# Feed-forward stage of a fused transformer pair: which engine does what in slabs 0 to 7 of a column group

## The chip, the cores and the metric

One core of one Trainium2 chip runs the whole program. The metric is the device time of one execution in microseconds (us); shown are the median and the extremes of three runs, and one further execution that was recorded by the profiler. Engines are called TensorE (PE in the rows), VectorE (DVE), ScalarE (ACT), GpSimd (POOL) and SyncE (SP, which here only issues transfers).

## What is computed

Two transformer blocks are applied, one after the other, to 256 tokens of width 2048 in float32. The first block has two feed-forward stages, and these are all that matters here:

```python
def _swiglu(h, w_gu, w_down):
    gate, up = jnp.split(h @ w_gu, 2, axis=-1)
    return (jax.nn.silu(gate) * up) @ w_down
```

with `w_gu` of 2048 x 11264 and `w_down` of 5632 x 2048. The second block modulates its norm with `mod = silu(c) @ w_ada + b_ada`, where `w_ada` is 2048 x 6144 per layer, two layers. It does not depend on the tokens, so the kernel computes it in small portions inside the feed-forward stages, one layer in each. The second block also needs `log_sigmoid` of 32 logits, which is done in five parts in the first feed-forward stage.

## The kernel before, in words

**Slabs.** All weights are streamed as slabs of 512 KB (128 partitions x 1024 columns of float32) through `stage`, a ring of four. A feed-forward stage has 11 column groups of 16 slabs: slabs 0 to 7 of a group make 512 columns of the gate, slabs 8 to 15 the same 512 columns of up (each slab holds two blocks of 128 rows). After the 11 groups come 88 slabs of `w_down`. The slab number within a group is `q`, the group `j`, the stage `f`; the two feed-forward stages are called stage 0 and stage 1 below.

**Precision by splitting.** TensorE reads a rounded high part and a rounded remainder of each weight. ScalarE makes the high part (`round_upto`, line 1708; semaphore `hi_done`). The remainder, weight minus high part, is made by GpSimd (`rest`, line 913; `lo_pool`) or by VectorE (`slab_lo`, line 2244; `lo_vec`). Set `by_vector` (lines 566 to 575) decides which; in the summed groups it keeps, of the slabs with odd `q` alone, those named in `BY_VECTOR` (line 85), so of (10, 15) only slab 15 counts. The remainder's end also frees the stage buffer: SyncE issues the load of slab n once slab n - 4 is released (`released`, `load`). TensorE does 8 matmuls with the high part (line 1130) and then 4 with the remainder (line 1135). The split slabs have four places of their own; a place is free when TensorE is done with the slab four before.

**Summed slabs.** In column groups 1 to 8 of each stage, gate slabs 3, 5 and 7 go another way: a product of two 2 x 2 block matrices with seven instead of eight block products. It needs sums of the slab's four column blocks of 256 (lines 2317 to 2329): `sum_slab` on VectorE computes `sums[0:2] = block0 - block1, block2` (line 2327, 512 columns, all operands of it in `stage`), then `sums[2]` (line 2328) and `sums[3]` (line 2329), all written to PSUM. The place in PSUM is the pair of banks that the up product of the group before has filled; for slab 3 it is free when VectorE has read that product (`gated(j-1)`, line 2284, semaphore `evacuated`), for slabs 5 and 7 when the sums before have been used. ScalarE copies the last three blocks as the plain high part (line 1719, `plain_hi`), waits for the sums, and copies them as the sums' high part (line 1722, `hi_done`). VectorE then makes the sums' remainder (`rest_sums`, line 2333) and GpSimd the plain remainder (`rest_plain`, line 920, after `slab_summed`). TensorE takes the plain high part (line 1159), the sums' high part (line 1163), the plain remainder (line 1166) and the sums' remainder (line 1169).

**VectorE's order.** VectorE runs one written-out list per group: for each q, at q = 3 first `gated(j-1)`; then `between`, which is `slab_lo` or `sum_slab`, the norm piece `ada` (lines 2257 to 2266) if one is placed at this slab, and `rest_sums`; then the turning of the product of the group before (`turn_act` at q = 8, 9, 11, 12 and `rest_act` at 11, 14); at q = 13 `sum_gate`, which joins the parts of the gate. The five parts of `log_sigmoid` stand at q = 1 of groups 2 to 6 of stage 0. ScalarE and GpSimd go through the slabs in the same order, each waiting in place.

**Norm pieces.** A norm piece is one load of 512 KB of `w_ada` into a ring of two (SyncE, line 819) and two multiply-adds on VectorE; every eighth adds a transpose and a sum. `ada_places` (line 91) puts 64 pieces of a layer on slabs of the column groups and 32 into the `w_down` part. SyncE issues the load of a piece right behind the load of the slab that it is placed at, once the piece two before is used.

Of the kernel before, what the change touches and what calls it, by code (L numbers as in the profile page):

```python
# [20 lines left out]
ALU = mybir.AluOpType  # L21
# [60 lines left out]
ADA_EARLY = 64  # L82
STR_SLABS, STR_GROUPS = (3, 5, 7), range(1, 9)
STR_COLS = WN // 2
BY_VECTOR = (10, 15)
TURN_ACT = {8: (0, 0), 9: (0, 1), 11: (1, 0), 12: (1, 1)}
ROUND_ACT, REST_ACT = (10, 13), (11, 14)

# [2 lines left out]
def ada_places():  # L91


    free = [i for i in range(25, GU_SLABS) if i % 16 not in (4, 6, 8, 9, 11, 12)]
    early = [free[m * len(free) // ADA_EARLY] for m in range(ADA_EARLY)]
    late = ADA_LOADS - ADA_EARLY
    return early + [GU_SLABS + 9 + m * (DOWN * DOWN_GROUPS - 24) // late for m in range(late)]
# [197 lines left out]
def build(nc, a, out, const, marks, final):  # L295

    ctx = ExitStack()
    with ctx:
# [6 lines left out]
        def sem(name):  # L305
            return ctx.enter_context(nc.semaphore(name))
# [132 lines left out]
        hi_done, lo_pool, lo_vec = sem("hi_done"), sem("lo_pool"), sem("lo_vec")  # L439
        act_hi, act_lo = sem("act_hi"), sem("act_lo")  # L440
        act_turned = sem("act_turned")
        slab_summed, plain_hi, plain_lo = sem("slab_summed"), sem("plain_hi"), sem("plain_lo")
        gate_copied, gate_summed, comb_hi, comb_ready = sem("gate_copied"), sem("gate_summed"), sem("comb_hi"), sem("comb_ready")
        ada_step, ada_load = sem("ada_step"), sem("ada_load")
        ada_turned, ada_summed, ada_folded = sem("ada_turned"), sem("ada_summed"), sem("ada_folded")
# [159 lines left out]
        def slab_split(n):  # L605

            return (lo_vec, nth_vec[n]) if n in by_vector else (lo_pool, nth_pool[n])
# [7 lines left out]
        def plain_part(n, which):  # L615

            return pws[:, nth_sum[n] % 2, which, :]

        def sums_of(n):

            up = PAIR[G_F1 if n < S_MIX else G_F2]
            return ps[:, 2 * up:2 * up + 2, :].rearrange("p b w -> p (b w)")

        def col_blocks(v):

# [1061 lines left out]
        def _(act):  # L1687
# [22 lines left out]
            def round_upto(n):  # L1710

                while cursor[0] <= min(n, len(slabs) - 1):
                    m = cursor[0]
                    if m in nth_sum:
                        k = nth_sum[m]
                        act.wait_ge(*slab_loaded(m))
                        if k > 2:
                            act.wait_ge(slab_done, summed[k - 3] + 1)
                        fn(plain_part(m, 0), stage[:, m % RING, STR_COLS:SLAB], ACT.Copy).then_inc(plain_hi, 1)
                        act.wait_ge(slab_done, before[m] + 1)  # L1720
                        act.wait_ge(slab_summed, k)
                        fn(slab_part(m, 0), sums_of(m), ACT.Copy).then_inc(hi_done, 1)
                    elif m not in plain:
                        act.wait_ge(*slab_loaded(m))
                        if before[m] is not None:
                            act.wait_ge(slab_done, before[m] + 1)
                        rounded_part(m).then_inc(hi_done, 1)
                    cursor[0] += 1
# [367 lines left out]
        def _(dve):  # L2096
# [179 lines left out]
            def ffn_vec(f, s0, g0, r):  # L2276
# [40 lines left out]
                def sum_slab(n):  # L2317


                    j, q = divmod(n - s0, 16)  # L2320
                    dve.wait_ge(*slab_loaded(n))
                    if q == STR_SLABS[0]:
                        dve.wait_ge(evacuated, g0 + j)
                    else:
                        dve.wait_ge(*slab_split(n - q + STR_SLABS[STR_SLABS.index(q) - 1]))
                    whole, sums = col_blocks(stage[:, n % RING, :]), col_blocks(sums_of(n))
                    chained(v.tensor_tensor(sums[:, 0:2, :], whole[:, 0:1, :].broadcast_to([P, 2, STR_COLS]), whole[:, 1:3, :], ALU.subtract), "sum1", n)  # L2327
                    chained(v.tensor_tensor(sums[:, 2, :], whole[:, 2, :], sums[:, 0, :], ALU.subtract), "sum2", n)
                    v.tensor_tensor(sums[:, 3, :], whole[:, 3, :], sums[:, 2, :], ALU.subtract).then_inc(slab_summed, 1)  # L2329

# [60 lines left out]
                for j in range(GU_GROUPS):  # L2391
                    for q in range(16):
                        if j > 0 and q == 3:
                            gated(j - 1)
                        between(16 * j + q)
                        if j > 0:
                            turns(j - 1, q)
                        if j in STR_GROUPS and q == 13:
                            sum_gate(j)
                        if j == 0 and q == 11:  # L2400
                            combine()
                        if j == 0 and q == 12:
                            rest_combined()
                        if (j, q) == (0, 7):
                            mean(r)
                        if (j, q) == (0, 9):
                            rstd_of(r)
                        if (f, j, q) == (0, 0, 13):
                            late_params()
                        if (f, j, q) == (0, 1, 1):  # L2410
                            dve.wait_ge(*act_out.after("cact"))
                        if f == 0 and 2 <= j < 7 and q == 1:
                            log_sigmoid(j - 2)
                for i in range(DOWN * DOWN_GROUPS):
                    if i == 3:
# [613 lines left out]
```

## Time and profile before

| | |
|---|---|
| median of three runs | 3055.74 us (3050.54 to 3060.22) |
| the profiled execution, own time | 3051.89 us |
| its span, first to last instruction | 3050.1 us |
| busy share of TensorE, VectorE, GpSimd, ScalarE | 99%, 72%, 50%, 49% |
| mean granted TensorE clock | 0.997 of full speed |

The span is what the profile's rows add up to; some 2 us of the execution lie around it. Idle time of an engine counts only where something later waits for it. TensorE's share is that of matmuls in flight, which overlap, so a stretch in which each matmul is slower looks as busy as any other.

### The profile page before, as it was taken

The page shows a single profiled execution, that of the slowest core. Times are in us where ns is not written, and L with a number is a line of the kernel's source. Part 1 is how long each engine was busy: PE and PEld are TensorE (multiplying, and loading weights), DVE is VectorE, ACT ScalarE, POOL GpSimd, SP SyncE. Part 2 cuts the span into 40 slices and gives each one's busy share as a digit, 9 for nine tenths or more (in the row PEclk, how much of TensorE's full clock was granted, in tenths as well). Part 3 has the DMA queues.
Part 4 walks back from the last instruction along what each step waited for, and adds up shares of the span by engine and source line. Part 5 has one row for each costly group of instructions (what it writes and reads, how often), then busy time and mean ns, then how long its engine had stood idle before and what let it go on. Part 6 is the DMA issues. An engine that isn't in the chain of part 4 may idle for free.

```text
span 3050.1 us, 48000 instructions
## 1 busy us (share of the span) xinstructions
PE 3007.1 (99%) x19120; PEld 2677.2 (88%) x19120; DVE 2202.8 (72%) x3446; ACT 1479.9 (49%) x1951; POOL 1537.1 (50%) x749
## 2 busy tenths in 40 slices
PE   9999999999999999999999999999999999999998
PEld 7878888888999999998887887888899998999997
DVE  4898886764324447777688888786579876789764
ACT  6444444444567555644544444444544444534454
POOL 6777865444565554585677775544550003720013
PEclk9999999999999999999999999999999999999999
DMA  7877887886777555465687887788576546565555
GB/s 221 271 243 265 267 279 259 290 288 191 218 187 180 153 167 159 146 169 201 193 278 253 265 279 256 263 289 300 175 221 184 162 148 211 179 196 180 152 183 180
DMA packets 491671, 663.43 MB, mean 218 GB/s; under 512 B 70440, under 2 KB 278040, under 8 KB 490936
## 3 DMA queue, kind: packets, MB, share of 16 engines
q1 hardware_dynamic: 485960, 655.85, 67.8%
q8 instruction: 150, 2.46, 0.4%
q0 software_dynamic: 4448, 2.94, 0.3%
q10 hardware_dynamic: 1040, 1.58, 0.2%
q14 instruction: 73, 0.60, 0.1%
HBM read 656.06 MB, written 2.11 MB: 216 GB/s over the span
## 4 chain that ended last, share of the span: by engine, by line
PE 73%; DVE 19%; DMA 3%; issue 3%; ACT 2%; POOL 1%; DVEq 0%; ACTq 0%; SPq 0%
PE ps L1130 21%; PE ps L994 20%; PE ps L1135 10%; PE ps L1000 10%; DVE ps L2301 5%; PE ps L1011 3%; DVE ps L2327 2%; DMA U<-in_w_ada 2%; DVE ps L2257 2%; DVE ps L2261 1%; DVE split_slabs L2333 1%; PE ps L1016 1%; PE ps L978 1%; DVE narrow_split_slabs L2244 1%; PE ps L1652 1%
## 5 line engine op out<-in xcount | busy, mean ns | idle before, releaser
L913 POOL TENSOR_TENSOR split_slabs<-stage,split_slabs 128x1024 fp32r<-128x1024 f32 x366 | 898.4, 2467 | 1017.2 <-ACT split_slabs L1708 1013.6
L1708 ACT ACTIVATE split_slabs<-stage 128x1024 fp32r<-128x1024 f32 x544 | 568.0, 1058 | 503.1 <-PE ps L1135 280.4
L1708 ACT ACTIVATE narrow_split_slabs<-stage 128x1024 fp32r<-128x1024 f32 (+1 forms) x437 | 457.4, 1051 | 607.4 <-PE ps L1000 454.8
L1130 PE MATMUL ps<-split_slabs,h_split 128*128 128x512 f32 x2904 | 721.5, 391 | 0.6 <-ACT split_slabs L1708 0.6
L1130 PEld LDWEIGHTS ps<-split_slabs,h_split 128*128 128x128 f32 x2904 | 543.1, 188 | 112.0 <-ACT split_slabs L1708 1.5
L994 PE MATMUL ps<-h_split,narrow_split_slabs 128*128 128x256 f32 x4928 | 621.6, 279 | 2.6 <-issue 1.9
L913 POOL TENSOR_TENSOR narrow_split_slabs<-stage,narrow_split_slabs 128x1024 fp32r<-128x1024 f32 (+1 forms) x182 | 441.2, 2434 | 315.5 <-ACT narrow_split_slabs L1708 315.2
L994 PEld LDWEIGHTS ps<-h_split,narrow_split_slabs 128*128 128x128 f32 x4928 | 587.0, 188 | 13.9 <-issue 8.7
L2244 DVE TENSOR_TENSOR split_slabs<-stage,split_slabs 128x1024 fp32r<-128x1024 f32 x178 | 259.3, 1458 | 246.3 <-ACT split_slabs L1708 245.5
L2244 DVE TENSOR_TENSOR narrow_split_slabs<-stage,narrow_split_slabs 128x1024 fp32r<-128x1024 f32 x255 | 339.8, 1336 | 125.9 <-ACT narrow_split_slabs L1708 124.8
L1135 PE MATMUL ps<-split_slabs,h_split 128*128 128x512 f32 x1452 | 389.0, 390 | 4.7 <-DVE split_slabs L2244 4.2
L1130 PE MATMUL ps<-split_slabs,act_split 128*128 128x512 f32 x1392 | 344.1, 389 | 0.0
L1000 PE MATMUL ps<-h_split,narrow_split_slabs 128*128 128x256 f32 x2464 | 331.3, 277 | 0.0
L1135 PEld LDWEIGHTS ps<-split_slabs,h_split 128*128 128x128 f32 x1452 | 271.9, 188 | 63.7 <-DVE split_slabs L2244 6.5
L1130 PEld LDWEIGHTS ps<-split_slabs,act_split 128*128 128x128 f32 x1392 | 261.2, 188 | 54.1
L1000 PEld LDWEIGHTS ps<-h_split,narrow_split_slabs 128*128 128x128 f32 x2464 | 304.0, 188 | 0.0
L2301 DVE STREAM_TRANSPOSE ps<-U 32x128 f32<-32x128 f32 x704 | 227.0, 322 | 9.7
L1135 PE MATMUL ps<-split_slabs,act_split 128*128 128x512 f32 x696 | 186.0, 389 | 0.0
L1135 PEld LDWEIGHTS ps<-split_slabs,act_split 128*128 128x128 f32 x696 | 130.6, 188 | 27.2
L2257 DVE SCALAR_TENSOR_TENSOR ps<-U,cact,ps 128x512 f32<-128x512 f32 x168 | 126.1, 751 | 37.9 <-DMA U<-in_w_ada 35.9
L920 POOL TENSOR_TENSOR plain_split<-stage,plain_split 128x768 fp32r<-128x768 f32 x48 | 88.7, 1848 | 90.2 <-DVE ps L2329 90.2
L2261 DVE SCALAR_TENSOR_TENSOR ps<-U,cact,ps 128x512 f32<-128x512 f32 x168 | 127.0, 756 | 6.0
(345 smaller groups left out, 3346.1 us busy)
## 6 DMA issues: line engine op xcount, KB each, us to landing
stage<-in_ffn_w_gu SPq DMA_DIRECT2D x352, 512.0 KB, 4.7
stage<-in_w_in SPq DMA_DIRECT2D x349, 512.0 KB, 3.8
U<-in_w_ada SPq DMA_DIRECT2D x192, 512.0 KB, 5.5
stage<-in_ffn_w_down SPq DMA_DIRECT2D x176, 512.0 KB, 5.3
stage<-in_w_out SPq DMA_DIRECT2D x96, 512.0 KB, 4.3
stage<-in_w_in SPq DMA_DIRECT2D x80, 128.0 KB, 2.9
stage<-in_w_branch_c SPq DMA_DIRECT2D x32, 192.0 KB, 3.4
stage<-in_cmp_w SPq DMA_DIRECT2D x8, 512.0 KB, 5.2
```

The lines of the kernel that those rows point to most:

```text
L913: nc.gpsimd.tensor_tensor(slab_part(n, 1, size(n)), stage[:, n % RING, 0:size(n)], slab_part(n, 0, size(n)).bitcast(F32), ALU.subtract).th ...
L920: nc.gpsimd.tensor_tensor(plain_part(n, 1), stage[:, n % RING, STR_COLS:SLAB], plain_part(n, 0).bitcast(F32), ALU.subtract).then_inc(plain ...
L994: mm(bank[:, c * S:(c + 1) * S], w[0][:, kk, at:at + P], moving(kk, i), start=first and c == 0 and kk == 0 and i == 0, stop=False)
L1000: ins = mm(bank[:, c * S:(c + 1) * S], w[1][:, kk, at:at + P], moving(kk, 0), start=False, stop=last and c == outs - 1 and kk == chunks - 1)
L1011: mm(bank[:, T * W2:(T + 1) * W2], hx[:, i, KC * k + kk, T * P:(T + 1) * P], w[0][:, kk, :], start=k + T + kk + i == 0, stop=False)
L1130: mm(ps[:, 2 * pair + T, :], stationary(kk, i)[:, T * P:(T + 1) * P], w[0][:, kk, :], start=first and kk == 0 and i == 0, stop=False)
L1135: ins = mm(ps[:, 2 * pair + T, :], stationary(kk, 0)[:, T * P:(T + 1) * P], w[1][:, kk, :], start=False, stop=last and kk == WK - 1)
L1708: return fn(slab_part(n, 0, size(n)), stage[:, n % RING, 0:size(n)], ACT.Copy)
L2244: v.tensor_tensor(slab_part(n, 1), stage[:, n % RING, :], slab_part(n, 0).bitcast(F32), ALU.subtract).then_inc(lo_vec, 1)
L2257: ins = v.scalar_tensor_tensor(total, w[:, 0, :], cact[:, 2 * k:2 * k + 1], total, ALU.mult, ALU.add)
L2261: v.scalar_tensor_tensor(sums, w[:, 1, :], cact[:, 2 * k + 1:2 * k + 2], total, ALU.mult, ALU.add).then_inc(ada_load, 1)
L2301: last = v.transpose(dst[turned_rows, :, :, rows], src[rows, :, :, turned_rows])
```

## The change

Four things are done. `BY_VECTOR` becomes (1, 10): VectorE makes the remainder of slab 1 in place of slab 15's, which goes to GpSimd. `ada_places` uses slabs 3, 5, 7, 10, 13, 14 and 15 of a group in place of 0, 1, 2, 3, 5, 7, 10, 13, 14 and 15, at the same number of pieces. The parts of `log_sigmoid` move from slab 1 to slab 14. And ScalarE copies block 0 of a summed slab to PSUM (columns of `sums[2]`, which the second subtraction writes only later), behind its plain high part, once the place is free; the first subtraction of `sum_slab` reads block 0 from there. VectorE's waits for the place in PSUM are ScalarE's now.

```diff
@@ -82,7 +82,7 @@
 ADA_EARLY = 64
 STR_SLABS, STR_GROUPS = (3, 5, 7), range(1, 9)
 STR_COLS = WN // 2
-BY_VECTOR = (10, 15)
+BY_VECTOR = (1, 10)
 TURN_ACT = {8: (0, 0), 9: (0, 1), 11: (1, 0), 12: (1, 1)}
 ROUND_ACT, REST_ACT = (10, 13), (11, 14)
 
@@ -91,7 +91,7 @@
 def ada_places():
 
 
-    free = [i for i in range(25, GU_SLABS) if i % 16 not in (4, 6, 8, 9, 11, 12)]
+    free = [i for i in range(25, GU_SLABS) if i % 16 in (3, 5, 7, 10, 13, 14, 15)]
     early = [free[m * len(free) // ADA_EARLY] for m in range(ADA_EARLY)]
     late = ADA_LOADS - ADA_EARLY
     return early + [GU_SLABS + 9 + m * (DOWN * DOWN_GROUPS - 24) // late for m in range(late)]
@@ -439,7 +439,7 @@
         hi_done, lo_pool, lo_vec = sem("hi_done"), sem("lo_pool"), sem("lo_vec")
         act_hi, act_lo = sem("act_hi"), sem("act_lo")
         act_turned = sem("act_turned")
-        slab_summed, plain_hi, plain_lo = sem("slab_summed"), sem("plain_hi"), sem("plain_lo")
+        block_copied, slab_summed, plain_hi, plain_lo = sem("block_copied"), sem("slab_summed"), sem("plain_hi"), sem("plain_lo")
         gate_copied, gate_summed, comb_hi, comb_ready = sem("gate_copied"), sem("gate_summed"), sem("comb_hi"), sem("comb_ready")
         ada_step, ada_load = sem("ada_step"), sem("ada_load")
         ada_turned, ada_summed, ada_folded = sem("ada_turned"), sem("ada_summed"), sem("ada_folded")
@@ -620,6 +620,14 @@
 
             up = PAIR[G_F1 if n < S_MIX else G_F2]
             return ps[:, 2 * up:2 * up + 2, :].rearrange("p b w -> p (b w)")
+
+        def sums_free(n):
+
+            s0, g0 = (S_F1, G_F1) if n < S_MIX else (S_F2, G_F2)
+            j, q = divmod(n - s0, 16)
+            if q == STR_SLABS[0]:
+                return evacuated, g0 + j
+            return slab_split(n - q + STR_SLABS[STR_SLABS.index(q) - 1])
 
         def col_blocks(v):
 
@@ -1717,6 +1725,8 @@
                         if k > 2:
                             act.wait_ge(slab_done, summed[k - 3] + 1)
                         fn(plain_part(m, 0), stage[:, m % RING, STR_COLS:SLAB], ACT.Copy).then_inc(plain_hi, 1)
+                        act.wait_ge(*sums_free(m))
+                        fn(col_blocks(sums_of(m))[:, 2, :], stage[:, m % RING, 0:STR_COLS], ACT.Copy).then_inc(block_copied, 1)
                         act.wait_ge(slab_done, before[m] + 1)
                         act.wait_ge(slab_summed, k)
                         fn(slab_part(m, 0), sums_of(m), ACT.Copy).then_inc(hi_done, 1)
@@ -2317,14 +2327,10 @@
                 def sum_slab(n):
 
 
-                    j, q = divmod(n - s0, 16)
                     dve.wait_ge(*slab_loaded(n))
-                    if q == STR_SLABS[0]:
-                        dve.wait_ge(evacuated, g0 + j)
-                    else:
-                        dve.wait_ge(*slab_split(n - q + STR_SLABS[STR_SLABS.index(q) - 1]))
+                    dve.wait_ge(block_copied, nth_sum[n])
                     whole, sums = col_blocks(stage[:, n % RING, :]), col_blocks(sums_of(n))
-                    chained(v.tensor_tensor(sums[:, 0:2, :], whole[:, 0:1, :].broadcast_to([P, 2, STR_COLS]), whole[:, 1:3, :], ALU.subtract), "sum1", n)
+                    chained(v.tensor_tensor(sums[:, 0:2, :], sums[:, 2:3, :].broadcast_to([P, 2, STR_COLS]), whole[:, 1:3, :], ALU.subtract), "sum1", n)
                     chained(v.tensor_tensor(sums[:, 2, :], whole[:, 2, :], sums[:, 0, :], ALU.subtract), "sum2", n)
                     v.tensor_tensor(sums[:, 3, :], whole[:, 3, :], sums[:, 2, :], ALU.subtract).then_inc(slab_summed, 1)
 
@@ -2409,7 +2415,7 @@
                             late_params()
                         if (f, j, q) == (0, 1, 1):
                             dve.wait_ge(*act_out.after("cact"))
-                        if f == 0 and 2 <= j < 7 and q == 1:
+                        if f == 0 and 2 <= j < 7 and q == 14:
                             log_sigmoid(j - 2)
                 for i in range(DOWN * DOWN_GROUPS):
                     if i == 3:
```

## Rows read from the trace of the kernel before

**Rows 1.** What TensorE waited for, stage 0's summed groups: total, times, longest (us).

```profile
PE ps L1163 <- ACT split_slabs L1722: 9.4, 7, 2.6
PE ps L1135 <- DVE split_slabs L2244: 1.7, 1, 1.7
PE ps L1169 <- DVE split_slabs L2333: 1.4, 1, 1.4
```

**Rows 2.** The same view, stage 1's summed groups.

```profile
PE ps L1163 <- ACT split_slabs L1722: 4.2, 9, 1.1
PE ps L1169 <- DVE split_slabs L2333: 2.7, 2, 1.4
PE ps L1135 <- DVE split_slabs L2244: 1.0, 1, 1.0
```

**Rows 3.** Busy time by stretch: length, engines, granted clock, DMA share and rate.

```profile
201.30:208.10 6.80, 4.24 (x23) 4.00 (x23) 6.49 (x8) 2.70 (x3) 4.18 (x2) 0.75 0.59 189
```

**Rows 4.** Timeline, TensorE, stage 1 group 3: slab 5's start, wait, slab 7's start.

```profile
1601.16 0.40 PE L1159 MATMUL ps<-plain_split,h_split 128*128 128x256 f32 x2
...
1602.40 0.98 PE L1163 MATMUL ps<-split_slabs,combined_split 128*128 128x256 f32 x6 [0.37 <-ACT split_slabs L1722]
...
1607.04 0.40 PE L1159 MATMUL ps<-plain_split,h_split 128*128 128x256 f32 x2
```

**Rows 5.** Timeline, all engines, stage 0 group 5, slabs 3 to 7.

```profile
251.49 1.23 DVE L2333 TENSOR_TENSOR split_slabs<-ps,split_slabs 128x1024 fp32r<-128x1024 f32 x1 [1.15 <-ACT split_slabs L1722]
...
252.48 2.39 POOL L913 TENSOR_TENSOR split_slabs<-stage,split_slabs 128x1024 fp32r<-128x1024 f32 x1 [0.16 <-ACT split_slabs L1708]
...
252.82 2.61 DVE L2327 TENSOR_TENSOR ps<-stage 128x512 f32<-128x512 f32 x1
...
255.46 0.43 DVE L2328 TENSOR_TENSOR ps<-stage,ps 128x256 f32<-128x256 f32 x1
...
256.45 1.03 ACT L1722 ACTIVATE split_slabs<-ps 128x1024 fp32r<-128x1024 f32 x1 [3.31 <-DVE ps L2329]
...
257.71 0.40 PE L1159 MATMUL ps<-plain_split,h_split 128*128 128x256 f32 x2
...
258.32 0.84 ACT L1719 ACTIVATE plain_split<-stage 128x768 fp32r<-128x768 f32 x1
...
259.04 2.43 DVE L2327 TENSOR_TENSOR ps<-stage 128x512 f32<-128x512 f32 x1
...
262.96 0.40 PE L1159 MATMUL ps<-plain_split,h_split 128*128 128x256 f32 x2
```

**Rows 6.** Timeline, VectorE and TensorE, from stage 0 group 3 slab 15 to group 4.

```profile
188.90 3.18 DVE L2244 TENSOR_TENSOR split_slabs<-stage,split_slabs 128x1024 fp32r<-128x1024 f32 x1
...
193.17 1.99 PE L1130 MATMUL ps<-split_slabs,h_split 128*128 128x512 f32 x8
...
193.64 0.76 DVE L2257 SCALAR_TENSOR_TENSOR ps<-U,cact,ps 128x512 f32<-128x512 f32 x1
...
195.78 2.30 DVE L2468 TENSOR_SCALAR U<-U 128x32 f32<-128x32 f32 x1
...
197.71 1.07 PE L1135 MATMUL ps<-split_slabs,h_split 128*128 128x512 f32 x4
...
200.46 1.40 DVE L2284 SCALAR_TENSOR_TENSOR U<-ps,rstd,U 128x512 f32<-128x512 f32 x2
...
204.77 1.43 PE L1163 MATMUL ps<-split_slabs,combined_split 128*128 128x256 f32 x5 [2.56 <-ACT split_slabs L1722]
```

**Rows 7.** Line 2327, first subtraction of the sums: ns shortest/median/longest, first and last start.

```profile
L2327 DVE TENSOR_TENSOR ps<-stage x48: 699/2417/2642, 60.8 to 1828.4; 128x512 f32<-128x512 f32 x48
```

**Rows 8.** VectorE's groups, stage 0: busy us, mean ns | idle before, releasers.

```profile
L2365 DVE TENSOR_TENSOR U<-U,ps 128x512 f32<-128x512 f32 x8 | 5.5, 687 | 0.3
```

**Rows 9.** ScalarE's groups, the same stretch.

```profile
L1792 ACT ACTIVATE U<-ps 128x256 f32<-128x256 f32 x8 | 3.0, 378 | 0.0
```

**Rows 10.** What SyncE's queue waited for, whole run: total, times, longest (us).

```profile
SPq L819 <- DVE ps L2261: 161.7, 103, 5.2
```

## The prediction

> **What bounds the kernel now.** TensorE is busy for 99% of the span, so only its gaps, and stretches at a low clock, can be given back. I read first what TensorE waited for, restricted to the summed column groups of both stages. There the waits are few and small: 9.4 + 1.7 + 1.4 us in stage 0 [rows 1] and 4.2 + 2.7 + 1.0 us in stage 1 [rows 2], 20.4 us in 21 waits. Sixteen are for the sums' high part (line 1163), three for the sums' remainder (line 1169) and two for a plain remainder that VectorE makes (line 1135). The rest of the kernel's gaps lie elsewhere and the change does not reach them.
>
> Each wait costs more than its idle time. Second view, stretches: from 201.3 to 208.1 us, behind the longest wait, the granted clock averages 0.75 [rows 3], that is, a quarter of 6.8 us or 1.7 us is lost to time at the lower of the two levels (1.2 instead of 2.4 GHz). There are two more such stretches in stage 0, behind the other waits of about 2 us, and none behind the short ones. Third, refilling: in stage 1 group 3 the way from the start of slab 5 to that of slab 7 takes 5.88 us with a wait of 0.37 [rows 4], and 5.25 us without one in stage 0 (257.71 to 262.96) [rows 5]; the difference less the wait is 0.26 us. So the ceiling of what the change can give is 20.4 + 3 x 1.7 + 21 x 0.26 = 31.0 us, 1.0% of the span.
>
> **Why the sums are late** has two reasons in the timelines. The first is the hold: the first subtraction runs from 252.82 to 255.43 while GpSimd's remainder runs from 252.48 to 254.87, and it ends 0.56 us behind it [rows 5]. The reader is to see that it did not run slowly but stood until GpSimd was done: the second subtraction, which has one operand in PSUM, takes 0.43 us for half the columns with no hold. From one such subtraction to the next, slab 5 to slab 7, it takes 6.22 us (252.82 to 259.04) while TensorE needs 5.25 us for the same two slabs: the sums fall behind by 1 us per step. The second reason is lateness ahead of slab 3. In stage 0, group 4, TensorE is done with the group before at 193.17 us, but VectorE comes to `gated` only at 200.46 [rows 6]: from 193.64 on there were two norm pieces (two halves of 0.76 us each, 1.5 us) and between them 3.8 us of `log_sigmoid`, most of it one 32-column instruction of 2.30 us, and TensorE then waits 2.56 us, until 204.77.
>
> **The change, part by part.**
> (a) Norm pieces and logarithms leave slabs 0 to 2. In group 4 this takes 6.8 us (193.64 to 200.46) from in front of `gated`; slab 1's remainder comes in its place, 1.23 us free and 3.18 us if held [rows 5, 6]. `gated` then starts 3.6 to 5.6 us earlier, more than the wait of 2.56 us, so that wait goes with its clock loss. The pieces that are moved take their loads with them: SyncE issues each behind the slab's own load. Pieces now stand three in a row at 13, 14 and 15 with a ring of two, so SyncE stands in front of the third load until VectorE has done the piece at 13, and the loads of the next group's slabs 0 to 3 are queued behind it. I cost this at nothing: the four stage buffers cover it. If the cover is gone, ScalarE gets slab 0 late and the wait shows at lines 1130 and 1135.
> (b) The copied block. Behind it the first subtraction reads `stage` once, like the second, which is never held. Bounds: 0.69 us, as the shortest of the 48 [rows 7] and as a 512-column instruction with one operand in PSUM [rows 8]; 2.4 us, the median now, if it is held all the same [rows 7]. I take 0.70. ScalarE's copy of 256 columns lies between 0.38 us (as many columns out of PSUM) [rows 9] and 0.84 us (three times as many out of `stage`) [rows 5]; I take 0.40. What is queued behind ScalarE's new wait is the high part of the sums and of the next slab, which waited for the sums before too; the first subtraction must now wait for ScalarE. The step from slab 5 to 7 becomes, along ScalarE: 2.71 us from the start of one sums' copy to the end of the next plain copy (256.45 to 259.16) [rows 5], 0.40 copy, 0.70 + 0.43 + 0.43 subtractions, and some 0.4 us for four handovers of 0.1 (as from 252.72 to 252.82): 5.1 us. Along VectorE the norm piece between (1.5) and the remainder (1.23) end together with that plain copy. 5.1 is under TensorE's 5.25, against 6.22 before, so lateness no longer grows within a group; the waits at slabs 5 and 7, all of stage 1's repeated ones, go. The margin is only 0.15 us, but `gated` starts early enough to lend more.
> The Trainium skill speaks against this part: "Perfetto Trace Analysis", section "Optimizing Scalar/DVE Operations", gives VectorE's access overhead as about 60 ns on SBUF and 125 ns on PSUM. By it the step would be 0.07 us longer, about 5.2 us. The trace does not bear it out: 0.687 us with a PSUM operand against 0.699 without [rows 7, 8].
> (c) Slab 15 goes to GpSimd, slab 1 to VectorE. The two waits at line 1135 (1.7 and 1.0 us) [rows 1, 2] are slab 15's: VectorE came to it late, at 188.90, and was then held to 192.08 [rows 6]. They go. But slab 1's remainder is the same kind of instruction, with the same hold, and I count the same sum as coming back there: 2.7 + 2 x 0.26 = 3.2 us.
> (d) `log_sigmoid` at slab 14: five parts, each of which can be held by up to 2.4 us per instruction while GpSimd works through slabs 8 to 15. Between nothing and about 5 us per part; VectorE saves 2 x 1.7 us per group by (b), which covers one or two holds, so I take nothing.
>
> **Sum.** 31.0 - 3.2 = 27.8 us less, against the profiled execution's 3051.9 us: 3024.1. The median of the runs is 3.8 us above that execution, so the forecast of a median is 3028 us.
>
> **Rivals.** Partial: the lateness goes but the chain does not get shorter, because the subtraction is held all the same or because ScalarE, which works in order, gives the copy late. Then stage 0's waits for line 1163 go with their clock and refilling (9.4 + 5.1 + 7 x 0.26 = 16.3 us) and the others stay: with the 3.2 us of (c), 13 us less, 3043 us. For it speaks the margin of 0.15 us; against it that no instruction of VectorE with a PSUM operand is seen held.
> No change: as the waits go, another takes their place, most likely SyncE's: it already waits 161.7 us, in 103 waits of up to 5.2 us, for the piece two before [rows 10], and bunched loads could make slabs arrive late. Within 9 us of now, 3056 us. Against it: none of the waits of [rows 1, 2] is put down to a transfer.
> Slower: slab 1's remainder. TensorE needs it 4.54 us after starting slab 0 (193.17 to 197.71) [rows 6]. VectorE now has three pieces, the logarithms and then this instruction in a row. If it ends later than that, every group waits at slab 1; if it ends as late as `gated` starts in group 4, 7.3 us after slab 0, the wait is 2.8 us, with clock and refilling 4.7 us, in 16 groups 75 us: 3056 - 31 + 75 = 3100 us. It decides from 2 us per group on, where the losses pass the 31 us. For it: holds of 2.3 and 3.18 us at just such instructions [rows 6]. Against it: VectorE has 6.8 us less to do in front of it than in group 4.
> The Trainium skill bears on this rival: "SBUF — State Buffer", section "Who interferes with whom", says that a VectorE instruction with two SBUF inputs contends with GpSimd's reads, that `tensor_scalar` in a two-port mode takes the shared pair, and that whoever issues first has it for its whole instruction. By that rule, slab 1's remainder and the logarithms move into contention while the subtraction leaves it; the trace agrees with its 2.30 and 3.18 us.
>
> **How the numbers follow.** Forecast (all waits but those of (c) go) 0.55, partial 0.25, no change 0.13, slower 0.07. A difference of 0.3%, 9 us, is about what a measurement of this kernel can tell from no change. Forecast and partial lie beyond it: faster 0.80, within 0.13, slower 0.07. The range reaches from the ceiling, 3055.7 - 31, less 6 us for the scatter of medians and for gaps that I have not counted, 3019, to the partial case with 3 us of scatter, 3046; only the last two cases lie outside.
>
> **What would show it.** Right: the first subtraction has a median of 0.7 us and is not held; ScalarE's copy takes about 0.4 us; `gated` starts within 3 us of TensorE's slab 0; lines 1163 and 1169 wait under 3 us together; no stretch of the column groups has a clock under 0.95. Wrong: line 1135 waits at slab 1, SyncE waits longer at line 819 and ScalarE for `stage`, or the subtraction stands at 2.4 us.

## The result, and the profile after

The changed kernel takes 3016.45 us (median of four runs, 3015.32 to 3022.75) against 3055.46 us for the kernel before on the same chip: ratio 0.988, 95% interval 0.986 to 0.9899. It is faster, as forecast, but 39.0 us of medians lie between the two where 27.8 were forecast, and the time falls below the range. The profiled execution takes 3015.76 us with a span of 3013.9, so the spans differ by 36.2 us.

First view, the chain of work that ended last, as shares of the span by engine: TensorE is busy for 99% of the span as before, but the chain is now its own. Before:

```profile
PE 73%; DVE 19%; DMA 3%; issue 3%; ACT 2%; POOL 1%; DVEq 0%; ACTq 0%; SPq 0%
```

After:

```profile
PE 95%; DVE 3%; ACT 1%; DMA 0%; issue 0%; POOL 0%; DVEq 0%; ACTq 0%
```

Second, busy time by stretch, after (columns as in [rows 3]): the summed groups of stage 0, the stretch of [rows 3], the summed groups of stage 1, and the end of stage 1's column groups.

```profile
58.00:450.00 392.00, 392.00 (x1966) 334.52 (x1966) 335.03 (x625) 199.86 (x239) 302.11 (x131) 1.00 0.80 276
...
201.30:208.10 6.80, 6.80 (x44) 6.12 (x43) 6.04 (x12) 3.95 (x6) 6.17 (x3) 1.00 0.81 263
...
1500.00:1890.00 390.00, 390.00 (x1938) 332.09 (x1937) 322.33 (x603) 195.81 (x231) 294.87 (x129) 1.00 0.81 278
...
1820.00:2100.00 280.00, 280.00 (x1237) 231.94 (x1236) 206.16 (x309) 120.98 (x130) 134.94 (x56) 1.00 0.80 281
```

The first and the last of these stretches in the kernel before:

```profile
58.00:450.00 392.00, 379.48 (x1876) 322.26 (x1875) 345.74 (x598) 180.44 (x204) 293.75 (x128) 0.99 0.79 263
...
1820.00:2100.00 280.00, 276.23 (x1242) 228.26 (x1241) 226.92 (x341) 123.30 (x137) 144.99 (x61) 1.00 0.81 274
```

After, TensorE has no gap at all in these stretches, at a clock of 1.00: none of the waits of [rows 1, 2] is left, and nothing has come in their place. Before, the last stretch lacked 3.77 us too: at slab 7 of group 8, a wait that [rows 2] has, and at slabs 13 and 14 of group 9, which lie outside the windows of the prediction.

Third, single lines after, which answer to [rows 7] and [rows 10]: the first subtraction (ns shortest, median, longest; first and last start),

```profile
L2333 DVE TENSOR_TENSOR ps<-ps,stage x48: 699/700/700, 62.5 to 1795.2; 128x512 f32<-128x512 f32 x48
```

The copy, the same view:

```profile
L1729 ACT ACTIVATE ps<-stage x48: 368/378/390, 62.0 to 1794.7; 128x256 f32<-128x256 f32 x48
```

SyncE's queue, whole run:

```profile
SPq L827 <- DVE ps L2271: 115.7, 70, 6.2
```

All 48 subtractions take 0.70 us, not one is held; the copy takes 0.378; SyncE's queue waits less for the pieces than before (115.7 against 161.7 us in all), though its longest wait is longer (6.2 against 5.2 us).

Fourth, the timeline of stage 0 group 4 after, which answers to [rows 6]:

```profile
184.18 2.28 DVE L2474 TENSOR_SCALAR U<-U 128x32 f32<-128x32 f32 x1
...
188.39 2.59 DVE L2254 TENSOR_TENSOR split_slabs<-stage,split_slabs 128x1024 fp32r<-128x1024 f32 x1
...
188.82 1.98 PE L1138 MATMUL ps<-split_slabs,h_split 128*128 128x512 f32 x8
...
190.90 1.40 DVE L2294 SCALAR_TENSOR_TENSOR U<-ps,rstd,U 128x512 f32<-128x512 f32 x2
...
193.35 1.07 PE L1143 MATMUL ps<-split_slabs,h_split 128*128 128x512 f32 x4
...
194.54 1.03 ACT L1732 ACTIVATE split_slabs<-ps 128x1024 fp32r<-128x1024 f32 x1 [1.82 <-DVE ps L2335]
...
197.69 0.88 PE L1171 MATMUL ps<-split_slabs,combined_split 128*128 128x256 f32 x6
...
199.35 1.03 ACT L1732 ACTIVATE split_slabs<-ps 128x1024 fp32r<-128x1024 f32 x1 [1.82 <-DVE ps L2335]
```

A logarithm and slab 1's remainder are held still (2.28 and 2.59 us), but `gated` starts 2.1 us after slab 0 (7.3 before), slab 1's remainder ends 2.4 us ahead of its need at 193.35, and the sums' high part of slab 3, ready at 195.57, lies 2.1 us ahead of TensorE's 197.69. The next one starts 4.81 us later, while TensorE needs 5.26 (the steps of the changed kernel are 4.80 us at the least and mostly under 5.26; the longest is 6.21 us, where a norm piece adds its transpose and sum).

### The profile page after: what moved, and what is told of

It reads as the page before. It is cut to its first block, busy times and chain, and to the rows that moved or that the text cites. A ratio compares the mean times of both kernels' runs of the same rounds, so it can differ in the third digit from the quotient of the medians.

```text
span 3013.9 us, 48048 instructions
## 1 busy us (share of the span) xinstructions
PE 2993.6 (99%) x19120; PEld 2672.2 (89%) x19120; DVE 2139.0 (71%) x3446; ACT 1501.6 (50%) x1999; POOL 1532.1 (51%) x749
## 4 chain that ended last, share of the span: by engine, by line
PE 95%; DVE 3%; ACT 1%; DMA 0%; issue 0%; POOL 0%; DVEq 0%; ACTq 0%
PE ps L1138 33%; PE ps L1002 20%; PE ps L1143 17%; PE ps L1008 10%; PE ps L1019 3%; PE ps L1171 2%; PE ps L1024 1%; PE ps L1167 1%; PE ps L986 1%; DVE narrow_split_slabs L2254 1%; PE ps L1660 1%; PE ps L1177 1%; PE ps L1439 1%; PE ps L1420 1%; PE ps L1174 1%; PE ps L1109 0%
```

## A yardstick for the experiments

From TensorE's first matmul with the sums at slab 3 of group 1 to that at slab 7 of group 8 the changed kernel takes 380.13 - 68.75 = 311.38 us, in both stages alike. From TensorE's timeline, before:

```profile
67.70 0.88 PE L1163 MATMUL ps<-split_slabs,combined_split 128*128 128x256 f32 x6
...
397.72 0.98 PE L1163 MATMUL ps<-split_slabs,combined_split 128*128 128x256 f32 x6 [0.48 <-ACT split_slabs L1722]
```

and after:

```profile
68.75 0.88 PE L1171 MATMUL ps<-split_slabs,combined_split 128*128 128x256 f32 x6
...
380.13 0.88 PE L1171 MATMUL ps<-split_slabs,combined_split 128*128 128x256 f32 x6
```

311.38 is seven groups of 42.98 us and 10.52 us from slab 3 to slab 7, and no kernel went below it: it is TensorE's own time. What a kernel takes over it is its loss, waits and all that they cost. The kernel before loses 330.02 - 311.38 = 18.6 us in stage 0 and 11.2 in stage 1.

The same can be done for the rest of the column groups, from that last matmul with the sums to the first matmul of `w_down`. After, it is 490.76 - 380.13 = 110.63 us, and the same in stage 1:

```profile
490.76 1.98 PE L1138 MATMUL ps<-split_slabs,act_split 128*128 128x512 f32 x8
```

Before, it is 510.07 - 397.72 = 112.35 us in stage 0, and 1948.96 - 1833.13 = 115.83 us in stage 1, that is, 1.7 and 5.2 us more:

```profile
510.07 1.98 PE L1130 MATMUL ps<-split_slabs,act_split 128*128 128x512 f32 x8
...
1833.13 0.98 PE L1163 MATMUL ps<-split_slabs,combined_split 128*128 128x256 f32 x6
...
1948.96 1.99 PE L1130 MATMUL ps<-split_slabs,act_split 128*128 128x512 f32 x8
```

So the kernel before loses 18.6 + 11.2 + 1.7 + 5.2 = 36.8 us in all, which is the difference of the spans, 36.2, but for 0.6 us. Of the other kernels, only three lose anything in these last stretches: the copied block alone 1.5 us in stage 0, `BY_VECTOR` alone 1.7 and 2.3, four copies 0.7 and 0.1.

The loss is the sharper measure: outside the column groups, profiled executions differ by several us without a cause in any wait (from the last sums to the end it was 1210.25 us in one execution of the changed kernel, 1217.25 in the one with two copies below). But each loss is that of one execution, and in the two of the changed kernel the sums of stage 0 group 4 lay 2.1 and 4.0 us ahead, so a loss of 1 us is not firm. All runs in one table, each ratio taken against the kernel before on the same chip (medians of that one 3056.48 us beside the first four rows of experiments, 3063.19 beside the next four, 3059.03 beside the last four). The intervals of many of the changed kernel's variants overlap with its own (0.986 to 0.9899 above, 0.9856 to 0.9882 in the table); there the losses tell more. The losses are those from slab 3 of group 1 to slab 7 of group 8:

| kernel | time, us | ratio to before, 95% interval | loss stage 0 | loss stage 1 |
|---|---|---|---|---|
| before | | 1 | 18.6 | 11.2 |
| before + pieces and logarithms moved | 3031.55 | 0.9925 (0.9912 to 0.9938) | 12.3 | 0 |
| before + copied block | 3028.72 | 0.9917 (0.9903 to 0.9931) | 9.7 | 0 |
| before + `BY_VECTOR` (1, 10) | 3050.77 | 0.9984 (0.9971 to 0.9996) | 23.9 | 7.9 |
| changed, old operand | 3025.07 | 0.9901 (0.9888 to 0.9915) | 8.4 | 0.4 |
| changed, `BY_VECTOR` (10, 15) | 3029.10 | 0.9887 (0.9873 to 0.9902) | 7.4 | 0 |
| changed, logarithms at slab 1 | 3021.92 | 0.9860 (0.9844 to 0.9876) | 1.1 | 0 |
| changed, pieces in old places | 3027.61 | 0.9883 (0.9869 to 0.9898) | 10.2 | 0 |
| changed, four copies | 3030.52 | 0.9891 (0.9876 to 0.9906) | 9.6 | 2.5 |
| changed, again | 3018.20 | 0.9869 (0.9856 to 0.9882) | 0 | 0 |
| before + pieces moved | 3035.01 | 0.9931 (0.9918 to 0.9945) | 15.1 | 0.3 |
| before + pieces moved + copied block | 3024.85 | 0.9895 (0.9881 to 0.9908) | 7.0 | 0 |
| changed, two copies | 3019.88 | 0.9875 (0.9861 to 0.9888) | 0 | 0 |

## The experiments: one part at a time

**Pieces and logarithms moved, nothing else.**

```diff
-    free = [i for i in range(25, GU_SLABS) if i % 16 not in (4, 6, 8, 9, 11, 12)]
+    free = [i for i in range(25, GU_SLABS) if i % 16 in (3, 5, 7, 10, 13, 14, 15)]
...
-                        if f == 0 and 2 <= j < 7 and q == 1:
+                        if f == 0 and 2 <= j < 7 and q == 14:
```

> The kernel before with the norm pieces and the logarithms moved and nothing else. By the theory that lateness ahead of slab 3 and the held subtraction are two faults that each cost their own waits: stage 0's waits for line 1163 go (9.4 us and their clock and refilling, 16.3 us in the prediction's partial case), stage 1's repeated ones stay, the first subtraction keeps its median of 2.4 us; about 3039 us. Rival 1, the parts only work together, since the sums still fall behind by 1 us per step: waits move to slabs 5 and 7, 3050 us or more. Rival 2, the moved pieces alone bring nearly all: 3022 us or less.

Ratio 0.9925, 3031.55 us: between the theory's 3039 and Rival 2's 3022, and the theory was wrong in kind. No wait for the sums is left in either stage, though the first subtraction is held as before. Its line (ns shortest, median, longest):

```profile
L2327 DVE TENSOR_TENSOR ps<-stage x48: 701/2422/2859, 62.2 to 1810.0; 128x512 f32<-128x512 f32 x48
```

What TensorE waited for in stage 0's summed groups (total, times, longest; so in all such rows below):

```profile
PE ps L1135 <- DVE split_slabs L2244: 8.9, 3, 7.7
```

The sums of stage 1 still come 6.03 us apart in most groups, against TensorE's 5.26, but the lead at slab 3 (from the end of the sums' high part to the first matmul that reads it) is now 2.2 to 3.7 us in every group, and two such steps use up 1.5. Stage 1 lost nothing at all. What stage 0 lost is new: three waits at slab 15 behind the logarithms, the longest of them in group 3. Its timeline:

```profile
189.37 7.01 POOL L913 TENSOR_TENSOR split_slabs<-stage,split_slabs 128x1024 fp32r<-128x1024 f32 x3 [3.88 <-ACT split_slabs L1708]
...
189.60 2.23 DVE L2468 TENSOR_SCALAR U<-U 128x32 f32<-128x32 f32 x1
191.86 2.27 DVE L2467 TENSOR_TENSOR U<-U 128x32 f32<-128x32 f32 x1
194.17 2.25 DVE L2468 TENSOR_SCALAR U<-U 128x32 f32<-128x32 f32 x1
196.45 1.23 DVE L2244 TENSOR_TENSOR split_slabs<-stage,split_slabs 128x1024 fp32r<-128x1024 f32 x1
...
197.74 2.08 PE L1135 MATMUL ps<-split_slabs,h_split 128*128 128x512 f32 x4 [7.70 <-DVE split_slabs L2244]
```

Three 32-column instructions of the logarithms, 0.18 us each when free, each stand nearly as long as one of GpSimd's three remainders. The wait of 7.70 us makes its group 53.51 us long, 10.5 over 42.98; behind it the granted clock averages 0.57 for 5.9 us, as the view by stretch shows:

```profile
197.70:203.60 5.90, 5.87 (x15) 4.67 (x16) 4.94 (x8) 1.31 (x2) 0.42 (x1) 0.57 0.79 274
```

**The copied block, nothing else.**

```diff
+                        act.wait_ge(*sums_free(m))
+                        fn(col_blocks(sums_of(m))[:, 2, :], stage[:, m % RING, 0:STR_COLS], ACT.Copy).then_inc(block_copied, 1)
...
-                    chained(v.tensor_tensor(sums[:, 0:2, :], whole[:, 0:1, :].broadcast_to([P, 2, STR_COLS]), whole[:, 1:3, :], ALU.subtract), "sum1", n)
+                    chained(v.tensor_tensor(sums[:, 0:2, :], sums[:, 2:3, :].broadcast_to([P, 2, STR_COLS]), whole[:, 1:3, :], ALU.subtract), "sum1", n)
```

> The kernel before with ScalarE's copy of block 0 and the first subtraction reading it, the pieces, logarithms and BY_VECTOR as before. Two faults: the first subtraction takes 0.7 us, the waits at slabs 5 and 7 of both stages go, the waits at slab 3 behind the logarithms (up to 2.56 us, three of them in stage 0 with a clock loss) stay; about 12 us less, 3043 us. Rival 2 (the pieces bring nearly all): 3050 us or more. Rival 3 (the copied block brings nearly all, as the faster sums also let VectorE come early to the next group): 3025 us or less.

Ratio 0.9917, 3028.72 us: between the first theory's 3043 and Rival 3's 3025, and nearer to Rival 3. The subtraction takes 0.70 us; the waits for the sums at slabs 5 and 7 go, and so do all of stage 1's. What TensorE still waits for in stage 0's summed groups, but for two short waits of 0.4 and 0.2 us:

```profile
PE ps L1171 <- ACT split_slabs L1732: 4.9, 3, 3.4
```

The longest is at slab 3 behind the logarithms, as expected. So either part alone gives back the whole 11.2 us of stage 1, and the two alone, 25 and 28 us, make 53, while the whole change makes 39 to 41, and the two together without the change of `BY_VECTOR` (below) 34. In stage 1 they are two cures of one fault, not cures of two.

**`BY_VECTOR` alone.**

```diff
-BY_VECTOR = (10, 15)
+BY_VECTOR = (1, 10)
```

> The kernel before with BY_VECTOR (1, 10) and nothing else. The prediction counted slab 15's two waits (3.2 us with clock and refilling) as coming back at slab 1: within 3 us of before, 3055 us, waits for line 1135 at slab 1. Rival, slab 1's remainder is in time where slab 15's was not: 3052 us, no wait for line 1135. Second rival, the prediction's slower case in small: behind the norm pieces of slabs 0 and 1 slab 1's remainder ends after TensorE wants it, 4.54 us after slab 0's start, and slab 3 later still: 3065 us or more.

Ratio 0.9984: little is gained in sum, but not for the reason that I had given. Slab 15's waits go and none comes at slab 1; instead the sums are later in stage 0, since slab 1's remainder now stands in front of `gated` together with the pieces and logarithms. TensorE's waits in stage 0's groups:

```profile
PE ps L1163 <- ACT split_slabs L1722: 13.2, 14, 3.4
PE ps L1169 <- DVE split_slabs L2333: 2.7, 2, 1.4
```

(9.4 and 1.4 us before, [rows 1].) Stage 0 loses 5.3 us more, stage 1 3.3 less; with what is lost behind the last sums it is 35.8 us in all against 36.8 before. The medians gain some 6 us (1 to 9 by the interval); what goes beyond the 1.0 us of this difference is not explained.

## The experiments: one part taken back

**The old operand**, with the copy still made and waited for.

```diff
-                    chained(v.tensor_tensor(sums[:, 0:2, :], sums[:, 2:3, :].broadcast_to([P, 2, STR_COLS]), whole[:, 1:3, :], ALU.subtract), "sum1", n)
+                    chained(v.tensor_tensor(sums[:, 0:2, :], whole[:, 0:1, :].broadcast_to([P, 2, STR_COLS]), whole[:, 1:3, :], ALU.subtract), "sum1", n)
```

> The changed kernel, its copy still made and waited for, but the first subtraction reads block 0 from stage as before. If the operand is what holds it: median 2.4 us again instead of 0.700, sums some 1.7 us later in each of the 48 slabs, time up by what the copied block is worth, 3016 + 8 to 15 us. If it was the order (the subtraction met GpSimd's remainder because VectorE came late): median near 0.7 us all the same and 3016 us.

The first subtraction's line:

```profile
L2333 DVE TENSOR_TENSOR ps<-stage x48: 700/1917/2028, 62.8 to 1807.5; 128x512 f32<-128x512 f32 x48
```

The operand it is: with the same order and the same wait for ScalarE, the median goes from 0.700 to 1.917 us (not 2.4, as it starts later, when part of GpSimd's remainder is over). The sums are 6.03 us apart again, and stage 0 loses 8.4 us. By the ratio the time is 6 us up on the changed kernel's first measurement (0.988) and 10 us on its second (0.9869), at the lower end of the 8 to 15 expected. Most of TensorE's waits there (3.6 of 4.5 us, in two) are for slab 1's remainder, the place of the prediction's slower case: it comes behind all that is late on VectorE.

**`BY_VECTOR` back to (10, 15)**, the reverse of the diff above.

> The changed kernel with BY_VECTOR (10, 15) as before: slab 15's remainder on VectorE, slab 1's on GpSimd. Theory: with the logarithms at slab 14, slab 15's remainder stands behind held instructions, as where pieces and logarithms were moved alone (one wait of 7.7 us for line 1135, in stage 0 alone): the same wait comes here, smaller as VectorE's sums are 1.7 us shorter, 3 to 10 us of waits with clock in stage 0, nothing in stage 1; 3021 to 3028 us. Rival, slab 15's waits came from VectorE's lateness and go with it: 3016 us, the change of BY_VECTOR is worth nothing.

TensorE's waits in stage 0's groups:

```profile
PE ps L1143 <- DVE split_slabs L2254: 4.4, 1, 4.4
```

As the theory had it: one wait, at slab 15 of group 3 behind the logarithms, and one group of 50.37 us (7.4 lost). Slab 15's remainder has to leave VectorE because the logarithms stand at slab 14.

**Logarithms back at slab 1**, the reverse of the second hunk of the first diff.

> The changed kernel with log_sigmoid back at slab 1 of groups 2 to 6 of stage 0. Theory: gated is late again behind it in these groups, TensorE waits at slab 3 for the sums, longest 1 to 3 us, in stage 0 alone; the copied block cures it within the group. Up by 5 to 10 us, 3021 to 3026 us. Rival, the norm pieces were what made gated late and the logarithms alone fit before slab 3: 3016 us.

The same view:

```profile
PE ps L1171 <- ACT split_slabs L1732: 0.5, 1, 0.5
```

A loss of 1.1 us, and a ratio that cannot be told from the changed kernel's. The place is as the theory said (slab 3 of group 4, where `gated` starts 4.8 us after slab 0), the size is the rival's. With slab 1's remainder on VectorE and slab 15's on GpSimd, the logarithms fit at slab 1 as well as at slab 14; other places were not tried.

**Norm pieces back in their old places**, the reverse of the first hunk.

> The changed kernel with the norm pieces where they were (slabs 0 to 3, 5, 7, 10, 13 to 15). Theory, from the copied block alone, where stage 1 had no wait left: the copied block and the logarithms' move are enough, pieces at slabs 0 to 2 only shorten the lead at slab 3; 3016 to 3020 us. Rival, slab 1's remainder now stands behind up to three pieces and ends after TensorE wants it (4.54 us after slab 0): waits for line 1143 in stage 0 or 1, 3025 us or more.

Stage 1 loses nothing, as the theory said; stage 0 loses 10.2, which it did not say. The rival has its one wait at slab 1 (line 1143), but more is waited for the sums. The same view:

```profile
PE ps L1171 <- ACT split_slabs L1732: 4.5, 2, 3.1
PE ps L1143 <- DVE split_slabs L2254: 2.4, 1, 2.4
```

**Pieces moved alone, and pieces moved with the copied block** (first hunk of the first diff on the kernel before; then with the copied block too).

> The kernel before with the norm pieces alone moved; logarithms at slab 1, BY_VECTOR (10, 15), no copied block. Theory that lead ahead of slab 3 is what counts: stage 1, which has no logarithms, gets back all of its loss (11.2 us in the groups, 5 behind them), as it did with pieces and logarithms moved; in stage 0 the groups with logarithms keep a gated that is 4 us late and waits at slab 3 for line 1163, 5 to 9 us with what they cost. 15 to 20 us less than before, ratio about 0.994. Rival, the logarithms were the larger part of the lateness: 10 us less or fewer.

> The changed kernel without its other two parts: BY_VECTOR (10, 15) and the logarithms at slab 1 as before, pieces moved and block copied. Theory that slab 15 is late only behind the logarithms of slab 14: with these back at slab 1 there is no wait at slab 15, at most one short wait at slab 3 behind a logarithm (0.5 us as with the logarithms put back alone); within 3 us of the changed kernel. Rival, the move of slab 15's remainder pays by itself: line 1143 waits at slab 15 of some groups, 5 us or more above the changed kernel.

Pieces alone: 0.9931, about as expected. Stage 1 loses 0.3 us, stage 0 still 15.1, with 8.0 us in ten waits for line 1163. It is the pieces that cure stage 1, the logarithms that keep stage 0 late. With the copied block on top the loss is 7.0 us in stage 0, and my expectation (within 3 us of the changed kernel) was wrong: the waits are at slab 3, not at slab 15 where the rival had them, but they are as dear as the rival's. The timeline of group 4 shows that it is not slab 15's remainder that is late:

```profile
187.20 1.22 DVE L2254 TENSOR_TENSOR split_slabs<-stage,split_slabs 128x1024 fp32r<-128x1024 f32 x1
...
188.14 7.26 POOL L921 TENSOR_TENSOR split_slabs<-stage,split_slabs 128x1024 fp32r<-128x1024 f32 x3 [4.37 <-ACT split_slabs L1716]
...
190.77 2.32 DVE L2474 TENSOR_SCALAR U<-U 128x32 f32<-128x32 f32 x1
...
193.12 2.33 DVE L2473 TENSOR_TENSOR U<-U 128x32 f32<-128x32 f32 x1
...
196.14 1.41 DVE L2294 SCALAR_TENSOR_TENSOR U<-ps,rstd,U 128x512 f32<-128x512 f32 x2
...
200.87 0.98 PE L1171 MATMUL ps<-split_slabs,combined_split 128*128 128x256 f32 x6 [1.96 <-ACT split_slabs L1732]
```

It ends at 188.42, and VectorE comes to the logarithms at 189.78, before TensorE starts slab 0 (189.88). But slab 1's remainder is GpSimd's here, which has three in a row until 195.40; two instructions of the logarithms are held for 2.3 us, and `gated` starts at 196.14, 6.3 us after slab 0. With the logarithms alone put back (above), where slab 1's remainder is VectorE's, the same view has GpSimd's last one ahead of slab 3 done at 192.77:

```profile
189.58 3.19 POOL L921 TENSOR_TENSOR split_slabs<-stage,split_slabs 128x1024 fp32r<-128x1024 f32 x1 [0.15 <-ACT split_slabs L1716]
```

There VectorE comes to them later (190.44, 1.3 us after slab 0), but only one is held, and `gated` starts 4.8 us after slab 0. So `BY_VECTOR` pays in two ways: it takes slab 15's remainder from behind the logarithms of slab 14, and it takes slab 1's from GpSimd, so that less stands in the way ahead of slab 3. The second is read from these two timelines; the two moves were not tried one by one.

## The experiments: how much lead is there?

ScalarE's copy of block 0 is made twice or four times, the extra ones into places of the sums that are overwritten later.

```diff
+                        fn(col_blocks(sums_of(m))[:, 3, :], stage[:, m % RING, 0:STR_COLS], ACT.Copy)
                         fn(col_blocks(sums_of(m))[:, 2, :], stage[:, m % RING, 0:STR_COLS], ACT.Copy).then_inc(block_copied, 1)
```

> The changed kernel in which ScalarE copies block 0 four times, three of them to places in the sums that are overwritten later: each sum comes 3 x 0.38 = 1.13 us later and the step from sum to sum goes from 4.80 to 5.93 us, over TensorE's 5.25. Theory that the lead at slab 3 (2.1 to 4.0 us in the changed kernel) is what counts: it pays 1.13 at slab 3 and 0.68 more at slabs 5 and 7 each, 2.5 us in all, so that waits come only in the groups whose lead was 2.1 us; 3016 to 3020 us. Rival, the step itself decides (the prediction gave it a margin of 0.15 us): waits at slabs 5 and 7 in all 16 groups, 0.5 us or more each with refilling, 3030 us or more.

> The changed kernel in which ScalarE copies block 0 twice (the first to a place that is overwritten later). From four copies, where the step from sum to sum was 5.72 us, each copy costs 0.31 us: the step is 5.11 us here, still under TensorE's 5.25. Theory that a step under 5.25 keeps its lead however small the margin: no wait in stage 1, the lead at slab 3 as in the changed kernel (3.99 us, here 3.68), 3 us or less above the changed kernel. Rival, the later sums push VectorE's other work and the next groups' lead shrinks group by group as with four copies: waits in the last groups, 5 us or more.

> The changed kernel once more, on the same chip as the three beside it, so that differences of 0.1 to 0.4% can be read. All theories: ratio to before 0.988, no wait of TensorE in the summed groups, 42.98 us from each group's slab 3 to the next one's.

Two copies: the step from sums to sums is 5.11 us, as expected, and nothing is lost. From the timeline, stage 1, group 6, slab 7, the changed kernel:

```profile
1711.94 1.02 ACT L1732 ACTIVATE split_slabs<-ps 128x1024 fp32r<-128x1024 f32 x1 [1.82 <-DVE ps L2335]
...
1716.47 0.88 PE L1171 MATMUL ps<-split_slabs,combined_split 128*128 128x256 f32 x6
```

The same with two copies:

```profile
1712.88 1.03 ACT L1733 ACTIVATE split_slabs<-ps 128x1024 fp32r<-128x1024 f32 x1 [1.82 <-DVE ps L2336]
...
1716.49 0.88 PE L1171 MATMUL ps<-split_slabs,combined_split 128*128 128x256 f32 x6
```

TensorE reads at the same time; the high part is ready 3.51 us ahead in the one and 2.58 in the other. With four copies the step is 5.72 us, and here the expected 2.5 us of lead to be paid was too little: the lead at slab 3 itself shrinks from group to group in stage 1 (3.07, 3.07, 1.84, 1.86, 1.42, 1.38, 1.33 us in groups 1 to 7), since VectorE's later work moves with the sums, and waits come in groups 6 and 7, with a loss of 2.5 us; stage 0 loses 9.6. So a step under 5.26 us keeps its lead, even at 5.11; a step over it lives on the lead and eats it.

No version beat the changed kernel clear of the noise: it is at TensorE's own time in all summed groups, as its second measurement shows again.

## Why the prediction was wrong, by its steps

- **What bounds the kernel, the ceiling of 31.0 us.** The step that, with the medians (below), put the time under the range. The waits that it counted cost 18.6 + 11.2 us in the yardstick and 1.7 us behind it in each stage (the wait of 1.4 us at slab 7 of group 8), 33.3 us in all. Less the 20.4 us of idle time and the 5.1 of clock, that leaves 0.37 us of refilling per wait on the average, not 0.26. And "The rest of the kernel's gaps lie elsewhere and the change does not reach them" was wrong: there are three waits in group 9 of stage 1, behind the window of [rows 2], which cost 3.5 us with the refilling behind them. They are gone in every kernel that loses nothing in stage 1's summed groups, the changed one among them, so it was the lateness of these groups that was handed on. TensorE's waits before, from 1860 to 2100 us:

```profile
PE ps L1135 <- DVE split_slabs L2244: 1.5, 1, 1.5
PE ps L1135 <- POOL split_slabs L913: 0.4, 1, 0.4
PE ps L1130 <- ACT split_slabs L1708: 0.3, 1, 0.3
```

- **(a)** Right: `gated` starts 5.2 us earlier in group 4 (7.3 to 2.1 after slab 0), within the 3.6 to 5.6. The three pieces in a row cost nothing; SyncE's queue waits less, not more.
- **(b)** Right in both prices, 0.70 and 0.378 us (0.70 and 0.40 taken). The step is 4.8 us, not 5.1. But "the waits at slabs 5 and 7, all of stage 1's repeated ones, go" was put down to (b); the pieces do it too, by lead. The partial case fell for that reason: it held that a subtraction held all the same keeps stage 1's waits, and where it was held, stage 1 lost nothing. The Trainium skill's "Perfetto Trace Analysis", section "Optimizing Scalar/DVE Operations", gives VectorE about 60 ns of access overhead on SBUF and 125 ns on PSUM, and the estimate from it was some 65 ns more for the subtraction with an operand in PSUM. The shortest of 48 was 0.699 us with all operands in `stage`, and all were 0.699 to 0.700 with one in PSUM, so the trace does not show it here (the result goes to PSUM in both).
- **(c)** The step of the forecast that failed: "I count the same sum as coming back there: 3.2 us". The hold came back, the wait did not: slab 1's remainder is held (2.59 us above, 1.2 to 2.6 us over the groups), but in group 4 it has 2.4 us to spare. Slab 15's remainder was held in just the two groups that wait for it, 3.18 and 2.40 us against 1.22 in the others, because VectorE came late there; once the pieces have moved it takes 1.22 us in all of stage 1 and nothing is lost, on VectorE or not.
- **(d)** Taken as nothing, because (b) would cover one or two holds. True of the changed kernel only because of (c): with slab 15 on VectorE the same logarithms cost 7.4 us. The two parts belong together, which I had not seen. The rule cited from the Trainium skill ("SBUF — State Buffer", section "Who interferes with whom"), that the first to issue has the shared pair for its whole instruction, agrees with the three instructions of 2.23 to 2.27 us, one behind each of GpSimd's remainders, and with the operand run, where the subtraction stands until GpSimd's remainder is over (1.917 us against 0.700).
- **The sum.** For the profiled execution 3024.1 us were forecast and 3015.8 measured. Of the 8.3 us between, 3.2 are (c), 2.3 the refilling, 3.5 the waits behind the window, and 0.7 go the other way outside the column groups, where executions differ by more than that. The median adds 3.1: 3.8 us above the profiled execution were assumed, and it is 0.7.
- **The range.** Its lower end was the whole ceiling and 6 us for scatter and for gaps not counted, 37 us; 39.0 came. The refilling and the waits behind the window, 5.8 us, used up the 6, and nothing was left for the medians: 2.6 us short.
- **The rivals.** No transfer and no engine took the waits' place. The slower case was to decide at slab 1: no wait is there in the changed kernel, but it shows as soon as VectorE has more to do (old operand, old pieces: 1.5 to 2.4 us each, in one or two groups of 16, never in all).

## What to carry to other kernels

When an engine is late, ask by how much per step and with what lead it starts; the waits show only where the lead has run out. Two changes that each restore the lead don't add up, so sum the losses of the stretch, not the gains of the parts, and look for the same lateness behind the stretch's end. An instruction moved from one engine to another changes two queues: ask what each of them holds up. Where the bound engine's time per period repeats to 0.01 us, that period is a far sharper measure of a part than the whole time.

## What was not expected of the hardware

- VectorE instructions without an operand in PSUM were held behind GpSimd even at 32 columns: 0.18 us became 2.23 to 2.33 us, nearly one whole remainder of GpSimd (2.4 us) each. Three small instructions in a row cost 6.8 us.
- An operand in PSUM frees a VectorE subtraction from this completely: 48 of 48 at 0.699 to 0.700 us, in the changed kernel, and no longer than 0.700 us in any of the nine runs that had it.
- Copies that follow one another on ScalarE cost less than they last: each copy shows 0.36 to 0.39 us, but adds 0.31 to the step (4.80, 5.11, and 5.72 with three more).
